# A two-layer trunk: the scan's differences rectified on ScalarE, low parts shared between GpSimd and VectorE, bias rows written 32 times

### Which function is being tuned?

```python
def ssd_chunked(x, dt, a, bm, cm):
    ...
    acs = jnp.cumsum(adt, axis=-1)
    ...
    decay_in = jnp.exp(jnp.where(tri, acs[..., :, None] - acs[..., None, :], -jnp.inf))
    cb = jnp.einsum('bcign,bcjgn->bcgij', cc, bc)
    y_diag = jnp.einsum('bcgrij,bcjgrp->bcigrp', cb[:, :, :, None] * decay_in, xc)
    ...
    y_off = jnp.einsum('bcign,bcgrpn,bcgri->bcigrp', cc, prev, jnp.exp(acs))
    return (y_diag + y_off).reshape(b, s, h, p)

def mamba2_mixer(h, in_w, conv_w, conv_b, dt_bias, a_log, d_skip, norm_w, out_w):
    zxbcdt = h @ in_w
    ...
    y = ssd_chunked(xs, dt, a, bm, cm) + d_skip[:, None] * xs
    y = y.reshape(bsz, s, SSM_D_INNER) * jax.nn.silu(z)
    yg = y.astype(jnp.float32).reshape(bsz, s, SSM_GROUPS, -1)
    yg = yg * lax.rsqrt(jnp.mean(jnp.square(yg), -1, keepdims=True) + LN_EPS)
    y = (yg.reshape(bsz, s, SSM_D_INNER) * norm_w).astype(h.dtype)
    return y @ out_w

def dilated_group(q, k, v, bias_tab, window, dil):
    ...
    sc = jnp.where(valid[None, :, None, None], sc + bias[None, None, None], -jnp.inf)
    ...
```

### What was edited?

The 16 blocks of differences of a group move from VectorE (subtract, then minimum with zero) to ScalarE (Relu of the negated difference, the exponent then taken with a factor of -1). Chunks 2 and 3 of each slab's low part that follows in the scan move from GpSimd to VectorE. Several products on VectorE are written as scalar_tensor_tensor. The bias rows are written 32 times instead of 128 times, two channel tiles earlier, and are read back by four transfers instead of one. The guess of the first experts moves behind the first group; the last off-diagonal product goes to another bank, so that the output product no longer waits for the last gate. In the second layer GpSimd makes both tiles' factors before it scales and shifts, and filler products are added ahead of two waits.

```diff
--- before.py
+++ after.py
@@
-        toeplitz_rows = nc.dram_tensor("toeplitz_rows", (AH, P, 384), F32).ap()
+        toeplitz_rows = nc.dram_tensor("toeplitz_rows", (AH, P // 4, 384), F32).ap()
...
+        zero = take(1)
...
+        def yo_bank(g):
+
+            return 5 if g < G - 1 else 3
@@ TensorE
                 for k in range(KD):
-                    if k % 2 == 0:
-                        pe.wait_ge(piece_low, 4 * g + k // 2 + 1)
+                    if g == 0 and k % 2 == 0:
+                        pe.wait_ge(piece_low, k // 2 + 1)
+                    elif k in (0, 2):
+                        pe.wait_ge(piece_low, 4 + 2 * (g - 1) + k // 2 + 1)
+                    elif k in (4, 6):
+                        pe.wait_ge(w_low_v, 8 + 2 * (g - 1) + k // 2 - 2 + 1)
...
-                mm(bank[5][:, :], bcT[:, G + g, P:2 * P], stT[:, :], start=True, stop=True).then_inc(yo_mm, 1)
+                if g == G - 1:
+                    pe.wait_ge(z_ready, G)
+                mm(bank[yo_bank(g)][:, :], bcT[:, G + g, P:2 * P], stT[:, :], start=True, stop=True).then_inc(yo_mm, 1)
             pe.wait_ge(yT_rest, 12)
-            pe.wait_ge(y_gated, G)
...
-                keep_clock(3, 6)
+                keep_clock(5, 6)
...
             router_logits(1, 0)
+            keep_clock(3, 6)
             turn_normed(1, 1)
@@ GpSimd
-                if i == 10:
+                if i == 8:
                     pool.wait_ge(tb_row, 1)
-                    pool.dma_start(toeplitz_rows, trow.unsqueeze(1).to_broadcast([AH, P, 384])).then_inc(tb_out, 16)
+                    pool.dma_start(toeplitz_rows, trow.unsqueeze(1).to_broadcast([AH, P // 4, 384])).then_inc(tb_out, 16)
...
-                for c in range(4):
+                for c in range(2):
                     low_chunk(pool, nc.gpsimd, piece_low, J_Z + 2 * (g + 1), c)
...
-                    skewed = bass.AP(tensor=toeplitz_rows.tensor, offset=toeplitz_rows.offset + P - 1,
-                                     ap=[[383, P], [P * 384, AH], [1, S]])
-                    pool.dma_start(bias[:, :, :], skewed).then_inc(tb_in, 16)
+                    for b in range(4):
+                        skewed = bass.AP(tensor=toeplitz_rows.tensor, offset=toeplitz_rows.offset + P - 1 - b,
+                                         ap=[[380, P // 4], [P // 4 * 384, AH], [1, S]])
+                        pool.dma_start(bias[bass.ds(b, P // 4, 4), :, :], skewed).then_inc(tb_in, 16)
...
-                    if n == 0 or n == 2:
+                    if n == 0:
+                        scale_shift(n, t, 4 * n + 2 * t + 2)
+                if n == 2:
+                    pool.wait_ge(xn_ready, TB * n + 2)
+                    for t in range(TB):
                         scale_shift(n, t, 4 * n + 2 * t + 2)
@@ ScalarE
+            def decay_exp(g):
+
+                act.wait_ge(dec_in[g % 2], 16 * (g // 2 + 1))
+                dec = dec_view(g)
+                for r in range(HG):
+                    for c in range(TB):
+                        hh = g * HG + r
+                        last = A(dec[:, r, c, :], dec[:, r, c, :], ACT.Relu, scale=-1.0, bias=dts[:, 3, c, hh:hh + 1])
+                last.then_inc(dec_sub, 1)
+                act.wait_ge(dec_sub, g + 1)
+                A(decays[g % 2], decays[g % 2], ACT.Exp, scale=-1.0).then_inc(dec_exp, 1)
...
+            decay_exp(0)
             act.wait_ge(tb_out, 16)
             load_decays(1)
-
-            def decay_exp(g):
-
-                act.wait_ge(dec_sub, g + 1)
-                A(decays[g % 2], decays[g % 2], ACT.Exp).then_inc(dec_exp, 1)
-
-            decay_exp(0)
@@ VectorE
+            def times(out, a, b):
+
+                return V.scalar_tensor_tensor(out, a, 1.0, b, ALU.mult, ALU.mult)
...
-            def decay_differences(g):
-
-                dve.wait_ge(dec_in[g % 2], 16 * (g // 2 + 1))
-                dec = dec_view(g)
-                for r in range(HG):
-                    for c in range(TB):
-                        hh = g * HG + r
-                        last = V.tensor_scalar(dec[:, r, c, :], dec[:, r, c, :], dts[:, 3, c, hh:hh + 1], 0.0,
-                                               ALU.subtract, ALU.min)
-                last.then_inc(dec_sub, 1)
...
-            decay_differences(0)
-            likely_experts(0)
             dve.wait_ge(xt_ready, 16)
             decay_weights(0)
-            decay_differences(1)
             for g in range(G):
+                for c in (2, 3):
+                    low_chunk(dve, V, w_low_v, J_Z + 2 * (g + 1), c)
                 if g:
                     yT_split(g - 1, 6)
...
-                link(V.tensor_tensor(y[:, g, 1, :], y[:, g, 1, :], xd[:, 1, :], ALU.add))
+                link(V.scalar_tensor_tensor(y[:, g, 1, :], y[:, g, 1, :], 1.0, xd[:, 1, :], ALU.mult, ALU.add))
                 dve.wait_ge(z_ready, g + 1)
-                V.tensor_tensor(y[:, g, :, :], y[:, g, :, :], zs[:, g % 2, :, :], ALU.mult).then_inc(y_gated, 1)
+                times(y[:, g, :, :], y[:, g, :, :], zs[:, g % 2, :, :]).then_inc(y_gated, 1)
...
-                    ins = V.tensor_scalar(y[:, g, t, :], y[:, g, t, :], st[:, t:t + 1], None, ALU.mult)
+                    ins = V.scalar_tensor_tensor(y[:, g, t, :], y[:, g, t, :], st[:, t:t + 1],
+                                                 ones[:, 0:1].to_broadcast([P, 512]), ALU.mult, ALU.mult)
                 ins.then_inc(y_ready, 1)
-                if g + 2 < G:
-                    decay_differences(g + 2)
+                if g == 0:
+                    likely_experts(0)
...
-            dve.wait_ge(tb_in, 16)
+            dve.wait_ge(tb_in, 64)
```

More of the change, by code:

```diff
@@ L571, in _ @@
                 pe.wait_ge(st_ready, g + 1)
-                mm(bank[5][:, :], bcT[:, G + g, P:2 * P], stT[:, :], start=True, stop=True).then_inc(yo_mm, 1)
+                if g == G - 1:
+                    pe.wait_ge(z_ready, G)
+                mm(bank[yo_bank(g)][:, :], bcT[:, G + g, P:2 * P], stT[:, :], start=True, stop=True).then_inc(yo_mm, 1)
             pe.wait_ge(yT_rest, 12)
-            pe.wait_ge(y_gated, G)
             def out_block(i, tiles, halves=(0, 1)):
-                if i < 12:
-                    pe.wait_ge(piece_low, 16 + i + 1)
+                if i < 2:
+                    pe.wait_ge(piece_low, 10 + i + 1)
+                elif i < 4:
+                    pe.wait_ge(w_low_v, 14 + (i - 2) + 1)
+                elif i < 12:
+                    pe.wait_ge(piece_low, 12 + (i - 4) + 1)
                 else:
-                    pe.wait_ge(w_low_v, 8 + (i - 12) + 1)
+                    pe.wait_ge(w_low_v, 16 + (i - 12) + 1)
                 w_high_, w_low_ = high_low(J_OUT + 2 * (i // 4), 4)
@@ L820, in project @@
                         if first and n3 == 0 and k % 2 == 0:
-                            pe.wait_ge(piece_low, 28 + 2 * (j - J_ATT) + k // 2 + 1)
+                            pe.wait_ge(piece_low, 20 + 2 * (j - J_ATT) + k // 2 + 1)
                         if u == 0 and n3 == 0 and k % 2 == 0:
@@ L882, in o_block @@
                 if k < 4:
-                    pe.wait_ge(piece_low, 28 + 24 + k + 1)
+                    pe.wait_ge(piece_low, 20 + 24 + k + 1)
                 else:
-                    pe.wait_ge(w_low_v, 12 + (k - 4) + 1)
+                    pe.wait_ge(w_low_v, 20 + (k - 4) + 1)
                 pe.wait_ge(att["oTl"], k // 2 + 1)
@@ L913, in _ @@
             T = nc.gpsimd.tensor_tensor
+            pool.memset(zero, 0.0)
             pool.memset(minus_half, -0.5).then_inc(pool_c, 1)
@@ L1301, in fold_router @@
                     shift = cst[:, C_LNB + 2 * L * KD:C_LNB + (2 * L + 1) * KD]
-                    link(V.tensor_tensor(shifted, w, shift.unsqueeze(2).to_broadcast([P, KD, RC]), ALU.mult))
+                    link(times(shifted, w, shift.unsqueeze(2).to_broadcast([P, KD, RC])))
                     link(V.tensor_reduce(folded[:, L * RC:(L + 1) * RC], shifted.rearrange("p k c -> p c k"), AX.X, ALU.add))
-                    last = V.tensor_tensor(w, w, gain.unsqueeze(2).to_broadcast([P, KD, RC]), ALU.mult)
+                    last = times(w, w, gain.unsqueeze(2).to_broadcast([P, KD, RC]))
                 last.then_inc(fold_row, 1)
@@ L1328, in likely_experts, with decay_weights @@
                 V.tensor_copy(first[:, L, :], at[:, 0:2]).then_inc(moe[L]["first"], 1)
+            def times(out, a, b):
+                return V.scalar_tensor_tensor(out, a, 1.0, b, ALU.mult, ALU.mult)
+            def decay_weights(g):
+                for c in range(TB):
+                    times(xdt[:, c, :].rearrange("p (r x) -> p r x", r=HG),
+                          xtok[:, g, c, :].rearrange("p (r x) -> p r x", r=HG),
+                          dts[:, 8, c, g * HG:(g + 1) * HG].unsqueeze(2).to_broadcast([P, HG, HD]))
+                dve.wait_ge(dec_exp, g + 1)
+                by_head = decays[g % 2].rearrange("p (r s) -> p r s", r=HG)
```

(8 more changed lines are left out.)

### What did one profiled run look like?

How to read it: one execution, slowest core, us unless ns; L and a number is a source line. 1 busy time by engine, 2 the same in 40 slices (tenths; PEclk the granted TensorE clock), 3 DMA queues, 4 the chain that set the end, 5 groups by cost and what they waited for, 6 DMA issues and landing times.

```text
span 1314.5 us, 16775 instructions
## 1 busy us (share of the span) xinstructions
PE 1236.2 (94%) x6482; PEld 742.1 (56%) x6482; DVE 491.3 (37%) x924; ACT 324.5 (25%) x515; POOL 219.0 (17%) x114
## 2 busy tenths in 40 slices
PE   7996978989999999999999799998999999999995
PEld 6885866754544445455444487866544445544442
DVE  3656987542222222222222425463322222222224
ACT  4665454121111111111111245440111111111110
POOL 2355548210000000000000375423000000000000
PEclk8998978989999999999999989998999999999998
DMA  9782224769999999999999823157599999999993
GB/s 373 185 211 97 96 103 179 283 256 392 427 427 430 427 428 429 429 428 428 429 429 428 354 72 134 52 224 284 237 399 428 429 428 428 429 429 428 429 426 144
DMA packets 34326, 429.43 MB, mean 327 GB/s; under 512 B 3712, under 2 KB 3872, under 8 KB 7024
## 3 DMA queue, kind: packets, MB, share of 16 engines
q1 hardware_dynamic: 30816, 414.01, 75.4%
q0 software_dynamic: 1232, 5.24, 2.6%
q10 hardware_dynamic: 2240, 9.66, 2.1%
HBM read 424.67 MB, written 4.23 MB: 326 GB/s over the span
## 4 chain that ended last, share of the span: by engine, by line
PE 48%; issue 39%; POOL 4%; DVE 4%; DMA 3%; ACT 2%; POOLq 0%; ACTq 0%; SPq 0%; DVEq 0%
PE bank L680 15%; PE bank L738 7%; PE bank L666 4%; PE bank L828 4%; PE bank L462 3%; POOL split_ring L414 3%; PE bank L586 2%; PE bank L826 2%; PE bank L891 2%; DMA decay_rows<-arena 1%; PE bank L727 1%; PE bank L728 1%; DMA ring<-in_out_w 1%; PE bank L643 1%; DMA arena<-in_xT 1%
## 5 line engine op out<-in xcount | busy, mean ns | idle before, releaser
L680 PE MATMUL bank<-ring,arena 128*64 128x512 f32 x1856 | 440.5, 595 | 0.0
L680 PEld LDWEIGHTS bank<-ring,arena 128*64 128x64 f32 x1856 | 165.1, 137 | 252.1 <-issue 228.4
L414 POOL TENSOR_TENSOR split_ring<-ring,split_ring 128x1024 fp32r<-128x1024 f32 x56 | 136.4, 2459 | 518.8 <-ACT split_ring L407 517.7
L738 PE MATMUL bank<-ring,arena 128*64 128x512 f32 x928 | 206.0, 596 | 1.7 <-DVE arena L1527 1.7
L1543 DVE TENSOR_TENSOR arena<-arena,bank 128x512 f32<-128x512 f32 x116 | 72.2, 681 | 181.4 <-PE bank L728 181.4
L738 PEld LDWEIGHTS bank<-ring,arena 128*64 128x64 f32 x928 | 64.0, 137 | 120.8 <-issue 117.6
L666 PE MATMUL bank<-arena 128*128 128x128 f32 x928 | 119.8, 284 | 2.8 <-DVE arena L1620 2.8
L666 PEld LDWEIGHTS bank<-arena 128*128 128x128 f32 x928 | 112.3, 198 | 2.9 <-issue 2.9
L1536 DVE SCALAR_TENSOR_TENSOR split_arena<-bank,arena,split_arena 128x512 fp32r<-128x512 f32 x58 | 43.5, 751 | 148.7 <-ACT split_arena L1174 148.7
L1174 ACT ACTIVATE split_arena<-bank,arena 128x512 fp32r<-128x512 f32 x58 | 39.9, 688 | 229.5 <-PE bank L738 229.5
L1523 DVE TENSOR_TENSOR arena<-arena,bank 128x512 f32<-128x512 f32 x29 | 20.0, 690 | 190.0 <-PE bank L680 190.0
(11 more groups left out here) (266 smaller groups left out, 1233.5 us busy)
## 6 DMA issues: line engine op xcount, KB each, us to landing
ring<-in_gate_w SPq DMA_DIRECT2D x54, 2048.0 KB, 18.0
ring<-in_up_w SPq DMA_DIRECT2D x54, 2048.0 KB, 18.1
ring<-in_down_w SPq DMA_DIRECT2D x54, 2048.0 KB, 15.3
ring<-in_in_w SPq DMA_DIRECT2D x9, 2048.0 KB, 20.8
ring<-in_out_w SPq DMA_DIRECT2D x4, 2048.0 KB, 9.9
ring<-in_gate_w SPq DMA_DIRECT2D x8, 1024.0 KB, 7.0
ring<-in_up_w SPq DMA_DIRECT2D x8, 1024.0 KB, 11.0
ring<-in_down_w SPq DMA_DIRECT2D x8, 1024.0 KB, 18.0
```

The lines of the kernel that those rows point to most:

```text
L414: unit.tensor_tensor(split_ring[:, j % RING, here], ring[:, j % RING, here], split_ring[:, (j + 1) % RING, here], ALU.subtract).then_inc(d ...
L680: last = mm(bank[out_bank][64 * e:64 * e + 64, :], exT[:, k, 64 * e:64 * e + 64], wide(base + first + e)[:, k, :], start=k == 0, stop=k == ...
L738: last = mm(bank[5 + c][64 * e:64 * e + 64, :], hidT[:, k, 64 * e:64 * e + 64], by_columns_down(base + 4 + e)[:, c, k, :], start=k == 0, s ...
```

### What were the times without the change?

| what | value |
|---|---|
| time, median of 3 runs | 1316.94 us (1311.27 to 1317.25) |
| the profiled execution: time, span | 1316.3 us, 1314.5 us |
| busy in the span: TensorE, VectorE, ScalarE, GpSimd | 94%, 37%, 25%, 17% |
| 60 to 112 us, channel tiles: TensorE busy, granted clock | 48.08 us, 0.97 |
| 112 to 148 us, first group: TensorE busy, VectorE busy, granted clock | 26.71 us, 32.18 us, 0.81 |
| 148 to 210 us, other groups: TensorE busy, VectorE busy, ScalarE busy, granted clock | 49.90 us, 51.61 us, 29.40 us, 0.85 |
| 210 to 262 us, output product: TensorE busy, granted clock | 51.10 us, 0.95 |

### What was expected?

TensorE was meant to set the pace, delayed by a loop through other engines. Waits 19 us, fewer waits perhaps 6, second layer some 2, less 2 for bias issues: net 25 us, giving 1292 us, range 1284 to 1304.

### Did it help?

New time over old: 0.9875, so faster.

The changed kernel took 1298.18 us (four runs, 1295.87 to 1298.66), the kernel before 1314.12 us in the same comparison (1311.27 to 1317.25): a ratio of 0.9875, 95% interval 0.9842 to 0.9908, so about 16 us less. The profiled executions' spans are 1296.3 and 1314.5 us.

The account below looks back on a forecast made before the run.

Parts of the forecast that it names:

- The main cause: Scan, 60 to 262 us: TensorE is kept waiting by a loop through other engines, starting with VectorE's 16 difference blocks a group.
- the forecast's 10.4: VectorE in the scan: 16 blocks of differences a group at 650 ns each on average, so 10.4 us.
- the forecast of 4 to 5.6 us: ScalarE in the scan: blocks of differences at 0.25 to 0.35 us for 128 columns, 4 to 5.6 us a group.
- The way to a slower result that the forecast named: ScalarE's blocks cost 0.65 us like VectorE's, a group exceeds 23 us, time about 1323 us; slower given 0.03.
- The first group's wait: TensorE's 8.8 us wait at L568: about 4.5 us go, since decays must still precede the first diagonal products.
- The 7.2 and the 4.8 us go whole: TensorE's waits at L558 (state product's operand, 7.2 us) and L586 (last gate, 4.8 us) vanish entirely.
- Fewer waits give back perhaps 6 us more: TensorE's diagonal products: 3.68 us without a wait before them, 6.93 after one; fewer waits save perhaps 6 us.
- The decay rows' wait: Wait behind the decay rows' slow write, 2.9 us: nearly all goes, the bias write being a quarter as large and earlier.
- The second layer's factor: Second layer: its factor comes some 2 us earlier.
- The four bias reads: GpSimd: three further issues of bias transfers may cost 2 us ahead of the output product's third slab.

### Why was the prediction right, and which of its terms were not?

The forecast was 1292 us, 1284 to 1304, faster; 1298.18 us was measured. Direction and range held: the gain is small, 1.25%, but the interval of the ratio ends at 0.9908. Of the forecast gain of 25 us, 16 came. The final time is only 6 us off, because the forecast started from 1316.94 us and the kernel before took 1314.12 us in the comparison; those 3 us are luck.

**The main cause stands.** The gain comes from taking the blocks of differences off VectorE. The kernel before with that alone took 1296.09 us against 1312.94, 16.9 us less. On VectorE they lay in a loop: differences, sums, gate, variance, GpSimd's factor, the operand of the next state product. There they took 9.2 us a group, not the forecast's 10.4, which multiplied the mean duration of blocks that overlap. On ScalarE the blocks take 4.8 us a group, which is what the forecast of 4 to 5.6 us had priced, and beside that loop.

The forecast read the mean of 650 ns as the price of a block on VectorE. It is not, as the shortest, the median and the longest of the 64 blocks show (ns, kernel before):

```profile
L1381 DVE TENSOR_SCALAR arena<-arena x64: 272/276/2423, 114.6 to 185.7; 128x128 f32<-128x128 f32 x64
```

The long ones ran beside GpSimd's chunks of 2.3 us: three in a row of 2.4 us each from 128.08 us on, while chunks ran until 134.98, and then thirteen in 2.6 us. So ScalarE, with a block every 0.30 us, is no faster at them. What the blocks left behind is the loop, and an engine that GpSimd held up. The way to a slower result that the forecast named, blocks of 0.65 us on ScalarE, rested on the same mean and did not come about; its 1323 us is worked out from no row.

**The first group's wait**, of 8.8 us, was to lose about 4.5, since the decays still have to be made; it lost 4.8. The size is right, in part by luck: the blocks themselves only went from 5.6 to 4.8 us. Another 2.2 us came from the product behind them, which lasted 4.45 us beside GpSimd's chunks and 2.29 us now that it starts ahead of them, and 1.5 us from VectorE's other work that no longer stands between the exponent and that product.

**"The 7.2 and the 4.8 us go whole"**, said of TensorE's waits for the state product's operand and for the last gate, is the step that failed, twice.

- The 7.2 us for the state product's operand fell to 2.2 us in the changed kernel, and to nothing with the differences alone moved. What stayed was made by a part that the forecast left out of the sum: the guess of the first experts, now on VectorE behind the first group. There it ran for 7.0 us beside GpSimd's chunks, in place of 2.5 us alone; a step of one column lasted 2.26 us in place of 0.16. With the guess alone put back, the changed kernel took 1290.11 us instead of 1298.18, which is 22.4 us less than the kernel before beside it, and the second to the fourth state product stood 35.1 us apart instead of 44.3. This is the main reason why 16 us came and not 25.
- The 4.8 us of the last gate became a wait further on. TensorE reached the output product earlier, but then waited 6.8 us for the fold of the router's gains, a small product whose input VectorE makes; and VectorE was held up by GpSimd's chunks. With the last off-diagonal product back in its old bank, and the wait for the gate with it, the time was 1296.79 us, so the move was worth nothing.

**"Fewer waits give back perhaps 6 us more."** In the changed kernel the third group's diagonal products still took 6.93 us behind a wait of 2.2 and another of 1.0 us, and TensorE's granted clock was 0.84 between 148 and 190 us, as in the kernel before. With the guess put back it was 1.00 there, and the products took 3.68 us. A short wait cost several times its length: 2.2 + 1.0 us of waits are gone, and the second to the fourth state product moved 9.2 us closer. Most of that lies in the third group, which took 24.6 us behind the longer wait and 17.8 us without it. So the mechanism was right, and the term depended on the last wait going.

**The decay rows' wait**, forecast at nearly 2.9 us, was sized too small. The rows' 32 KB took 17.1 us to land behind the large bias write and 6.1 us in the changed kernel. With the bias rows written 128 times again, at the old place, and read by one transfer, the trace showed 5.5 us of cost, because the tile behind the wait also ran 2.3 us longer; the time was 1301.50 us, 3.3 us more at the medians, with overlapping intervals.

**The small terms.** The second layer's factor was to come 2 us earlier: from the first layer's ranking product to the second's the profiles differ by 1.7 us (642.3 us after, from 258.26 to 900.53; 643.9 before, from 275.68 to 919.61), and with the differences alone moved, the second layer as it was, it took 643.5. The four bias reads kept GpSimd 2.6 us in place of 1.2, 1.4 us more where 2 were forecast.

**The account** of the two profiled executions, 18.2 us apart: 3.3 in the first 45 us, which the change did not make; 4.4 up to the first state product (7.7 less those 3.3), where the bias write acts; 9.7 from there to the first normalised tile's transposes (136.3 to 126.6 us); 0.8 for the rest. In those 9.7 us the differences alone are worth 16.6 (136.3 to 119.7), and the rest of the change takes 6.9 back.

**What stays open.** Rewriting VectorE's products as scalar_tensor_tensor was not tried by itself. The traces show no gain from it: the router's 128x320 product lasted 10.65 us so written beside GpSimd's four chunks, and 10.75 us as tensor_tensor. For one product they show a small loss: the scaling by GpSimd's factor, now with a broadcast second input, took longer, here in the kernel before and in the changed one:

```profile
145.97 2.45 DVE L1422 TENSOR_SCALAR arena<-arena 128x512 f32<-128x512 f32 x2 [0.83 <-POOL arena L945]
```

```profile
132.79 2.98 DVE L1441 SCALAR_TENSOR_TENSOR arena<-arena 128x512 f32<-128x512 f32 x2 [0.83 <-POOL arena L961]
```

GpSimd's two products beside it went from 2.40 to 2.94 us, and TensorE's wait for the scaling from 0.4 to 1.0 us. Nor was it tried whether the blocks of differences would have cost as little on VectorE with GpSimd's chunks out of their way; the part of the loop and the part of the holding up are not told apart.

### What carries over to other kernels?

When work is taken off an engine in a loop, list everything that the change puts into the freed place, small steps too, and price each as it runs beside its neighbours and not alone: a guess of small steps that took 2.5 us alone took 7.0 us in the loop, and cost about 8 us, about a third of what the change gains without it. Look at the median of a group beside its mean, too: here the mean of 650 ns hid blocks of 0.28 us that GpSimd held up. And ask of every wait that goes what TensorE meets next, and whether that is ready earlier too; a wait that goes in front of work that is held up elsewhere only moves.

### What did the runs show of the hardware that was not expected?

VectorE and GpSimd held each other up. Two chunks of a low part on each at the same time took 5.35 us on VectorE and 6.63 us on GpSimd; VectorE alone took 2.35 us for two, and GpSimd beside small steps 4.67 us. Steps of one column that read two tensors in SBUF lasted 2.14 to 2.32 us beside GpSimd's chunks, with all low parts back on GpSimd, and 0.16 us without; the step of one column with one tensor input lasted 0.15 us in the same place. The router's product waited through four chunks in a row, and through the issue of the bias reads ahead of them, in the changed kernel's timeline of both engines:

```profile
199.77 2.69 DVE L1359 SCALAR_TENSOR_TENSOR arena<-arena 128x320 f32<-128x320 f32 x1
...
204.67 2.63 POOL L971 DMA_DIRECT2D arena<-toeplitz_rows  x4
...
206.33 10.65 DVE L1359 SCALAR_TENSOR_TENSOR arena<-arena 128x320 f32<-128x320 f32 x1
207.32 9.31 POOL L415 TENSOR_TENSOR split_ring<-ring,split_ring 128x1024 fp32r<-128x1024 f32 x4
```

The Trainium skill, page "SBUF — State Buffer", section "Who interferes with whom", says that a VectorE instruction with two SBUF inputs contends with a GpSimd instruction that reads SBUF, and that one with a single SBUF input does not, outside certain modes. The steps of one column agree: 2.14 to 2.32 against 0.15 us. But some instructions with one SBUF input were held too, a cast of eight columns (1.74 us in place of 0.17) and blocks of differences (2.4 us, with a median of 0.28); whether they ran in such a mode no run here shows. For those modes the page also says that whoever issues first has the shared ports for its whole instruction while the other blocks. The 10.65 us are longer than that would give, as they last through four chunks of 2.3 us each.

Two executions of the same instructions can begin at different clocks. The changed kernel, and the one with only the last off-diagonal product back in its old bank, run the same instructions up to the first product of the decay sums, and reached it at 44.15 and at 47.41 us, with 0.93 and 0.80 granted between 20 and 45 us.
